# Separate score and sum units in attention, and the sample's second FFN beside the last tile's

### What is the reference?

```python
def trunk_layer(x, k_past, v_past, mem_k, mem_v, layer_idx, p):
    x = post_norm(x, swiglu_half(x, ffn1_w_gu, ffn1_w_down), ln1_g, ln1_b)
    q, k, v, gu, gv = split(x @ w_in)
    a = diff_attention(q, k_all, v_all, q_start, lam)   # softmax_1 - lam * softmax_2, ALiBi, chunk-causal, 4 heads
    a = rms_norm(a) * subln_g * (1 - lam_init)
    g_out, v_rows = spatial_gating(gelu(gu), gelu(gv), ...)
    x = post_norm(x, concat(a, g_out) @ w_out, ln2_g, ln2_b)
    x = post_norm(x, cross_attention(x, mem_k, mem_v, wq, wo), ln3_g, ln3_b)
    x = post_norm(x, swiglu_half(x, ffn2_w_gu, ffn2_w_down), ln4_g, ln4_b)
    return x, k, v, v_rows

xp, kp, vp, _ = trunk_layer(xp, None, None, mem_k, mem_v, l, p)        # prompt: 16 sequences of 2048, width 1024
xs, ... = trunk_layer(xs, cache_k, cache_v, cache_mem_k, cache_mem_v, l, p)   # sample: 32 streams of 32 positions, cache of 4096
```

### What was edited?

Attention steps become two units, `sc` (scores and exponentials) and `sm` (sums). Gating (`gate`) and the weighing of the heads (`head`) become streams of their own, ranked around "mid", and so do the loads of the residual rows (`load`). The exponentials get two more buffers, in the normalised rows' buffers `xn[1]`, and the attention's transposed output takes the queries' place. The sample's late part moves from `r[0]` and `xb[0]` to the key and value buffers and waits for the last tile's attention instead of tile 6's store; its memory keys and values are double-buffered; its second FFN uses the last tile's weight chunks. The bias operands of the cache scores are padded with zeros from 2 to 128 rows, two passes of `weigh` take two blocks each, and constants of the cost model change.

```diff
-Q0, GT0, AT0, U0 = 0, 4, 8, 8
+Q0, GT0, AT0, U0 = 0, 4, 0, 8
-MIX = (8, 9, 10, 11, 4, 5, 6, 7)
+MIX = (0, 1, 2, 3, 4, 5, 6, 7)
...
 def behind(t):
-    return 2 if t in FAST else 1
+    return BEHIND[t in FAST][t % NQ > 0]
+BEHIND = ((1, 1), (2, 2))
...
+    def with_gs(f, t):
+        return [v for u in gu(f, t) for v in ([u, ("gs", f, u[3], u[4])] if u[5] == 3 and shared(f, t) else [u])]
     if before is not None:
-        units += gu(2, before) + dn(2, before)
+        units += with_gs(2, before) + dn(2, before)
     if after is not None:
...
+        units += with_gs(1, after)
...
+        for t in (before, SMP) if before == LAST else (before,):
+            units += [("lna", 3, t)] + [(v, 3, t, b) for b in range(blocks(t)) for v in ("lng", "lnb")]
...
+def shared(f, t):
+
+    return (f, t) in ((1, ORDER[0]), (2, LAST))
...
-    gate = [("ga", t)] + [u for b in range(4) for u in (("gb", t, b), ("mix", t, b))]
...
     for i, (h, J) in enumerate(steps):
-        units.append(("at", t, i))
...
-        if h > 0:
-            units += [(late, t, h - 1) for late in FOLLOW[(t % NQ > 0) + 2 * (t in FAST)].get(J, ())]
-    units += [("at", t, len(steps) + j) for j in range(behind(t))]
-    units += [("af", t, 3), ("as", t, 3), ("ag", t, 3), ("afT", t, 3)]
+        units.append(("sc", t, i))
+        if i >= behind(t):
+            units.append(("sm", t, i - behind(t)))
+    units += [("sm", t, len(steps) - behind(t) + j) for j in range(behind(t))]
...
+def gate_units(t):
+
+    units = [("ga", t)] + [u for b in range(4) for u in (("gb", t, b), ("mix", t, b))]
...
+def head_units(t):
+
+    return [(k, t, h) for h in range(4) for k in ("af", "as", "ag", "afT")]
...
     units += norm(2, SMP)
-    units += [("gs", 2, fc, part) for pair in range(11) for part in "gu" for fc in (2 * pair, 2 * pair + 1)]
-    units += [("ds", i) for i in range(2 * NFC)]
-    units += [("lna", 3, SMP), ("lng", 3, SMP, 0), ("lnb", 3, SMP, 0)]
...
-MM5, MM2, MM1, TR = 0.217, 0.109, 0.085, 0.065
-ACT5, DVE5, POW = 0.62, 0.70, 1.3
+BACKLOG = 0.7
+MM5, MM2, MM1, TR = 0.216, 0.109, 0.057, 0.056
+ACT5, DVE5, POW = 0.60, 0.69, 1.13
...
-            t = max(t, self.free.get(work.ops[0][0], 0.0))
+            t = max(t, self.free.get(work.ops[0][0], 0.0) - BACKLOG)
...
     streams = {
+        "load": [("load", t, ("xf", t)) for t in ORDER[2:]],
...
+        "gate": [("gate", t, u) for t in ORDER for u in gate_units(t)],
+        "head": [("head", t, u) for t in ORDER for u in head_units(t)],
...
-        for rank, name in enumerate(("norm", "mid", "smp", "mem", "dense")):
+        for rank, name in enumerate(("load", "norm", "head", "mid", "gate", "smp", "mem", "dense")):
...
-        biasL = sb("biasL", [2, 160], BF16)
-        biasR = sb("biasR", [2, 512], BF16)
+        biasL = sb("biasL", [128, 160], BF16)
+        biasR = sb("biasR", [128, 512], BF16)
...
-        Pt = [[Pj[j][:, m, :] for j in range(2)] for m in range(2)]
+        Pj += [xn[1][j][:, :].rearrange("p (m t) -> p m t", t=TT) for j in range(2)]
+        Pt = [[Pj[j][:, m, :] for j in range(4)] for m in range(2)]
...
-        late = r[0][:, 1:4, :].rearrange("p b n -> p (b n)")
+        rS = kTb[:, 0:2048].bitcast(F32).rearrange("p (b n) -> p b n", b=1)
+        late = kTb[:, 2048:8192].bitcast(F32)
+        lateV = vSb[:, 0:4096].rearrange("p (k n) -> p k n", n=512)
+        lateU = vSb[:, 4096:8192]
...
+        memS = [lateU, late[:, 0:2048].bitcast(BF16)]
...
-            def attention(t, i):
-                if t in FAST:
-                    sums(t, i - 2)
-                    scores(t, i)
-                else:
-                    scores(t, i)
-                    sums(t, i - 1)
...
-                for b in range(4):
-                    op = e.tensor_scalar(out=av[:, b, :], in0=o(1, b), scalar1=rz[:, 4 + b:5 + b], scalar2=None, op0=ALU.mult)
+                for k, c in ((6, 129), (7, 0)):
+                    b = 2 * (k - 6)
+                    op = e.tensor_tensor(out=av[:, b:b + 2, :], in0=PS[k][:, c:c + 258].rearrange("p (b n) -> p b n", n=129)[:, :, 0:128],
+                                         in1=rz[:, 4 + b:6 + b].unsqueeze(2).to_broadcast([128, 2, 128]), op=ALU.mult)
...
             def load_sample():
                 sp.wait_ge("kept_x")
-                sp.wait_ge("y_out", LAST - 1, 0)
-                e.dma_start(out=r[0][:, 0, :], in_=keep_x).then_inc(*M.landed("keep_x", ("keep_x",)))
-                sp.wait_ge("up", 2, LAST - 1, NFC - 1)
+                sp.wait_ge("O", LAST, 3)
+                e.dma_start(out=rS[:, 0, :], in_=keep_x).then_inc(*M.landed("keep_x", ("keep_x",)))
```

### What does the profiler show before the change?

How to read it: one execution, slowest core, us unless ns; L and a number is a source line. 1 busy time by engine, 2 the same in 40 slices (tenths; PEclk the granted TensorE clock), 3 DMA queues, 4 the chain that set the end, 5 groups by cost and what they waited for, 6 DMA issues and landing times.

```text
span 3389.6 us, 62938 instructions; the slowest of 8 cores (3372.1 to 3389.6 us)
## 1 busy us (share of the span) xinstructions
PE 3130.3 (92%) x23380; PEld 1969.6 (58%) x23380; DVE 1684.4 (50%) x3477; ACT 1054.0 (31%) x1584; POOL 254.7 (8%) x409
## 2 busy tenths in 40 slices
PE   7998878999999998999899999999999988989796
PEld 3655744565646575565756656565665556547455
DVE  3244543565434644445546564457544546344634
ACT  1023143412143224542242331432224322552110
POOL 1011101110000000000011111101000000000000
PEclk9999988999999999999999999999999999999899
DMA  8997977987876555446387988769554453414578
GB/s 166 193 188 172 206 149 150 193 205 213 222 192 178 174 175 149 126 124 201 131 208 189 236 191 217 194 160 219 187 160 151 131 182 125 125 56 149 181 223 269
DMA packets 183504, 598.04 MB, mean 176 GB/s; under 512 B 21794, under 2 KB 35236, under 8 KB 177704
## 3 DMA queue, kind: packets, MB, share of 16 engines
q1 hardware_dynamic: 136872, 457.94, 41.3%
q0 software_dynamic: 46336, 136.08, 25.3%
HBM read 642.57 MB, written 87.43 MB: 215 GB/s over the span
## 4 chain that ended last, share of the span: by engine, by line
PE 79%; DMA 12%; DVE 3%; issue 2%; ACT 2%; SPq 0%; POOL 0%; DVEq 0%; ACTq 0%; POOLq 0%
PE psa L1027 20%; PE psd L1027 11%; PE psa L1074 10%; PE pso L1141 5%; PE psd L1074 5%; PE pso L1129 5%; PE pso L1297 4%; PE pss L1129 3%; PE pss L1141 3%; PE pss L1276 2%; DMA sb_ring<-w_gu 2%; PE pso L1027 2%; DMA scr_dn<-sb_ring 2%; DMA sb_ring<-scr_dn 1%; DMA scr_win<-sb_ring 1%
## 5 line engine op out<-in xcount | busy, mean ns | idle before, releaser
L1027 PE MATMUL psa<-sb_xb,sb_ring 128*128 128x512 bf16 x3512 | 842.3, 382 | 25.2 <-DMA sb_xb<-xpT 17.2
L1074 PE MATMUL psa<-sb_ring,sb_hT 128*128 128x256 bf16 x3608 | 560.6, 274 | 4.9 <-DVE sb_r L1632 1.8
L1027 PEld LDWEIGHTS psa<-sb_xb,sb_ring 128*128 128x128 bf16 x3512 | 332.5, 98 | 385.7 <-issue 39.1
L1027 PE MATMUL psd<-sb_xb,sb_ring 128*128 128x512 bf16 x1848 | 463.3, 384 | 13.9 <-DVE sb_sg L1679 4.3
L1074 PEld LDWEIGHTS psa<-sb_ring,sb_hT 128*128 128x128 bf16 x3608 | 347.8, 98 | 49.1 <-issue 6.8
L1074 PE MATMUL psd<-sb_ring,sb_hT 128*128 128x256 bf16 x1760 | 332.1, 274 | 2.2 <-DMA sb_ring<-scr_dn 2.2
L1613 ACT ACTIVATE sb_P<-pss,sb_alibi 128x512 bf16<-128x512 f32 (+3 forms) x303 | 252.8, 852 | 190.1 <-PE pss L1276 188.5
L1464 ACT ACTIVATE sb_sg<-psa 128x512 f32<-128x512 f32 x221 | 131.8, 597 | 553.1 <-PE psa L1027 552.8
L1027 PEld LDWEIGHTS psd<-sb_xb,sb_ring 128*128 128x128 bf16 x1848 | 174.3, 99 | 208.4 <-issue 35.3
L1679 DVE SCALAR_TENSOR_TENSOR sb_sg<-sb_sg,psa 128x512 f32<-128x512 f32 x221 | 151.6, 687 | 257.8 <-ACT sb_sg L1464 257.4
L1684 DVE TENSOR_TENSOR sb_hT<-psa,sb_sg 128x512 bf16<-128x512 f32 x218 | 150.2, 690 | 114.3 <-PE psa L1027 113.5
(11 more groups left out here) (324 smaller groups left out, 3642.0 us busy)
## 6 DMA issues: line engine op xcount, KB each, us to landing
sb_ring<-scr_gu SPq DMA_DIRECT2D x298, 512.0 KB, 4.4
sb_ring<-scr_dn SPq DMA_DIRECT2D x150, 512.0 KB, 4.7
sb_ring<-w_gu POOLq DMA_DIRECT2D x76, 512.0 KB, 9.2
sb_gb<-lng SPq DMA_DIRECT2D x32, 1024.0 KB, 7.9
sb_ring<-scr_win SPq DMA_DIRECT2D x61, 512.0 KB, 5.8
scr_gu<-sb_ring SPq DMA_DIRECT2D x44, 512.0 KB, 7.7
sb_ring<-w_dn POOLq DMA_DIRECT2D x37, 512.0 KB, 8.5
sb_r<-xp SPq DMA_DIRECT2D x32, 512.0 KB, 7.0
```

What stands on the lines that cost most here:

```text
L1027: op = e.matmul(acc["gu"][:, 0:T], lhsT=s[:, c:c + 128], rhs=src[:, kc, 0:T], start=kc == 0, stop=kc == KC - 1)
L1074: op = e.matmul(acc[pr][:, b % 2 * 256:b % 2 * 256 + 256], lhsT=h[:, fc, b * 128:(b + 1) * 128], rhs=s[:, lin % 8 * 256:lin % 8 * 256 + 25 ...
```

### How long did it take before?

| what | before |
|---|---|
| median of 3 runs | 3395.28 us (3392.49 to 3420.88) |
| span of the profiled execution, slowest core | 3389.6 us (3372.1 to 3389.6 over the cores) |
| PE busy | 3130.3 us (92%) |
| DVE busy | 1684.4 us (50%) |
| ACT busy | 1054.0 us (31%) |
| mean granted TensorE clock, slowest core | 0.966 |
| DMA moved | 598.04 MB, mean 176 GB/s |
| chain that ended last | PE 79%, DMA 12%, DVE 3%, issue 2%, ACT 2% |

### What was predicted before the run?

TensorE was taken to bound the kernel, so time moves by its idle stretches, granted clock and work leaving it. Gains of 10 + 20 + 15 = 45 us gave 3350 us, 8 times in 10 between 3305 and 3395 us.

### Did it help?

The edit saved 3.1% of the run time.

| | before | after |
|---|---|---|
| median | 3393.89 us (4 runs) | 3290.41 us (4 runs, 3287.05 to 3294.13) |
| ratio | 1 | 0.9689, 95% interval 0.9645 to 0.9733 |
| span of the profiled execution | 3389.6 us | 3285.5 us |
| PE busy, same 23380 matmuls | 3130.3 us | 3079.9 us |
| PE not busy in the span | 259.3 us | 205.6 us |

The account below looks back on a forecast made before the run.

Parts of the forecast that it names:

- Step 1: Kernel's end: shared chunks save 12 us of TensorE idle and some 3 us of clock, less 5 us lost; 10 net.
- The tail: Behind the last matmul: four blocks of the last tile besides the sample's, two VectorE passes of 1.3 us each; 5 us lost.
- Step 2: From about 3040 us: sample's chain before its second FFN fills last tile's norm waits; 15 us filled, 5 us of clock.
- Step 3: Attention and norms: separate units and four exponential buffers cut weighing waits, leave dense work for norm waits; 15 us.
- The rival that I named: Kernel's end: sample's latency chain delays the shared FFN; with worse order in other tiles, 3435 us; slower by over 1%: 0.05.
- A term put at nothing: TensorE's work: no product leaves it, the change only moves and reorders work; no gain counted.

### Why was the prediction wrong?

The forecast was 3350 us, between 3305 and 3395, faster; measured were 3290.41 us, ratio 0.9689. The direction was right, the size less than half of what came, and the sum put the gain in the wrong place.

**Main cause of the outcome.** The new order of the units, with the two buffers more that it uses, carries most of the 103.5 us, by an estimate about 90. The bias products of the sample's cache scores, padded from 2 to 128 rows, carry about 13 by an estimate from the traces, and the sample's late part nothing that shows. With everything of the change but the late part the kernel ran at 0.9694 of the time before, with all of it at 0.9689; with the late part, the padded rows and two merged VectorE passes alone (and the order as before) at 0.999 (0.9965 to 1.0015). The order works by keeping dense FFN work for the norms: the waits of TensorE at the norms' transposes fell from 87.6 to 30.2 us, and in the stretches that had them, such as 1530 to 1700 us, the granted clock rose from 0.94 to 1.00 and the busy time from 155.39 to 170.00 us. Over the whole, 53.7 us of idle time went and 50.4 us of busy time with 23380 matmuls in both. Of the 50.4 us, 22 are the clock (139.7 us busy at 1.2 GHz before, 95.4 after), about 17 the ends of matmuls in front of stops (205 stops before, 102 after) and about 13 the padded rows; the last two are estimates from the traces.

**Three parts, and each, taken out alone, costs about half of the gain or more.** The residual loads in a stream of their own: a tile's down projection started 22 to 28 us after its gate and up in four tiles and starts at once now; with the loads put back alone the kernel took 3338.5 us, about 50 us more. Score and sum units, with gating and weighing free to move and four exponential buffers: the attention of a tile holds 9 to 30 us less dense work; with the attention put back alone 3344 to 3361 us. Durations in the cost model nearer to the trace: with the old ones alone put back 3349.5 us, and the dense work of tile 3 ran out 21 us early. All three put back together cost no more than one (3345.9 us), and the new durations alone in the kernel before made it slower (1.0028). Their shares can't be added: in each of the three runs waits for the normalised rows came back, to 44.6, 53.3 and 47.2 us from 30.2. How much of each 50 us belongs to the part itself is not shown: terms of 0.1 us and less in the cost model moved other kernels by 10 to 40 us through the order alone, and no run disturbed the final order by something unrelated. Which member of the attention part matters most was not tried either.

**Step 1, the end: 10 us net from shared weight chunks.** The step said that the second FFN of the sample ran alone for 50 us before, stopped by its chunks, with 17 us behind the last matmul. The last matmul starts at 3377.2 us, so 12.4 us lay behind it and 17 us of idle time, not 12, ahead of it. The mechanism was right for the FFN itself: from the start of the last tile's FFN to the last matmul 40.2 us were lost before and 11.6 after. The tail was mis-sized: behind the last matmul, 5 us more were forecast, and it grew from 12.4 to 26.2 us, by 13.8, because the four blocks of the last tile and the sample's block are normalised one after another, and before all but the sample's had been done under the sample's FFN. With the second FFN unshared and all else as after, one time was 3298.4 us, 8 us more than 3290.4.

**Step 2, the fill: 20 us from the sample's chain in the last tile's norm waits.** The step said that the sample's chain, moved beside the last tile's norms, fills TensorE's idle time there. This failed. From the last attention's end to the start of the last tile's FFN 26.4 us were lost before and 43.1 after. Two chains of latency, both waiting, ran side by side, and the dense work was used up before them: in 3060 to 3145 us TensorE is busy for 60.66 of 85 us, at clock 0.78, against 63.39 of 84 us at 0.86 before. The rival that I named, the sample's chain delaying the shared FFN, did happen, at 17 us and not as slower in all: these 17 us and the tail's 13.8 are about what sharing saved, 28.6 us. From the last attention's end to the end it was 359.2 us before and 360.2 us after. With the whole late part put back and the rest of the change kept, about 22 us were lost ahead of the last tile's FFN and about 43 from its start to the last matmul, much as before.

**Step 3, the order: 15 us.** The step said that freer units and four exponential buffers leave dense work for the norm waits. The mechanism was right, and this is the term that put the forecast out of range: about 90 us came, six times as much. I counted the waits on the weighing (12.2 us) and took a small share of the norm waits (54.7 us in the largest group), as if these were only softened. I did not see that a wait is paid more than once, as idle time, in the clock of the matmuls behind it (eight of 512 columns take 3.57 us behind such waits, 1.73 ahead of them) and in the end of the matmul in front of it, and that the residual loads were tied to the end of gate and up, which the diff showed. The kernel before had 12 to 18 us of TensorE lacking in each of three stretches of the middle, at clock 0.93 to 0.94, and I priced the middle from one table of waits over the whole span. Those three stretches alone lack 45 us, three times the term.

**A term put at nothing.** The prediction held that the change only moves and reorders work. But the bias products of the sample's cache scores, padded from 2 to 128 rows, save the matmuls around them 0.2 us each time, an estimate of 13 us for 64 of them.

### What carries over to other kernels?

Where a Python scheduler orders work for engines in a fixed order, price its freedom as work: what a stream is tied to, and how much filler is left where the latency chains are. Read the loss by stretch (idle time and clock together), not the waits by group over the span. Two latency chains put side by side did not fill each other here (the loss went from 26.4 to 43.1 us); the norm waits were filled by dense work that waits for nothing. And where several parts of a change feed one resource, leave one out at a time and also put one in alone: here leaving out gave 50 to 70 us for each and putting the durations in alone gave a loss of 9 us.

### What did the runs show that I had not expected?

The time is sensitive to small terms of the cost model. Taking 0.1 us from one unit of gating and 0.01 us from a sample matmul, with the same instructions in another order, moved the kernel before by 0.29% (ratio 0.9971); with the late part in place, these and two more small terms moved it from 0.999 to 0.9874. Of the 6289 units there, 2552 stand in another place, and the gating term by itself accounts for 2464 of them. A difference of 1% between two orders made by such a scheduler is no proof of the idea behind the edit until the order itself is held fixed.

Padding the bias products of the sample's cache scores from 2 to 128 rows made TensorE faster. Their own recorded time hardly changes (383 ns for 512 columns before, 379 after), but the start times around them do. The timeline before and then after (start us, us, engine, line):

```profile
1691.17 1.46 PE L1027 MATMUL psa<-sb_xb,sb_ring 128*128 128x512 bf16 x6
1692.56 0.39 PE L1356 MATMUL psd<-sb_biasR,sb_biasL 2*128 2x512 bf16 x1
1692.87 0.41 PE L1360 MATMUL psd<-sb_kTb 128*128 128x64 bf16 x8
1693.12 0.59 PE L1027 MATMUL psa<-sb_xb,sb_ring 128*128 128x512 bf16 x2
```

```profile
1655.82 1.46 PE L1027 MATMUL psa<-sb_xb,sb_ring 128*128 128x512 bf16 x6
1657.11 0.38 PE L1322 MATMUL psd<-sb_biasR,sb_biasL 128*128 128x512 bf16 x1
1657.33 0.40 PE L1326 MATMUL psd<-sb_kTb 128*128 128x64 bf16 x8
1657.56 0.60 PE L1027 MATMUL psa<-sb_xb,sb_ring 128*128 128x512 bf16 x2
```

From the first to the last of these rows it is 1.95 us before and 1.74 after. In nearly all of the 64 products with 512 columns, the product with 2 rows starts about 96 ns late behind its neighbour (312 ns instead of 216), and the next matmul about 101 ns late behind it (317 instead of 216); with 128 rows both delays are gone. 64 times 0.2 us is about 13 us, an estimate. It fits the losses: up to 2600 us of work, the kernels with the padded rows, the late part and the merged passes lost 14 us less (279 to 265) and 18 us less (259 to 241) than those of nearly the same order without them; single cores differ by 10 us and more, so this is support and not proof. Why the row count matters to the neighbours no run here shows, and the padding was not run alone.
